# Weights of pairs 2 to 7 read earlier, a load ring that grows in three steps, and half-column filling in a 512-token decoder layer

## The chip, the cores and the metric

The kernel runs on the 8 cores of one Trainium2 chip. Each core computes the last 64 of the 512 tokens it is given (a core's own window of the sequence), and nothing is exchanged between cores. The metric is the device time in microseconds of the slowest core. The kernel before takes 1108.34 us (median of 3 runs, 1107.85 to 1109.93).

## The reference

One decoder layer: RMSNorm; one wide projection `w_in`; a sliding-window attention branch; an RWKV-7 branch, which is a scan over the tokens; sigmoid gates that merge both; an output projection; a SwiGLU FFN; a final RMSNorm. Cut to what matters here:

```
p = rms_norm(x) @ w_in
q, k_att, v_att, rw, gate_a, gate_b = split(p)
rw = rw + (previous_token(rw) - rw) * mu               # r, k, v (1024 wide each), dw, da, dg
decay = exp(-exp(-softplus(-(decay_bias + tanh(dw) @ decay_up)) - 0.5))
a = sigmoid(iclr_bias + da @ iclr_up); g = sigmoid(dg) @ gate_up
S = S * decay + (S @ -kk) (kk * a)^T + v k_mod^T; y = S r   # per head, token by token
merged = sigmoid(gate_a) * (y_attn @ w_branch_attn) + sigmoid(gate_b) * ((norm(y) + bonus) * g @ w_branch_rwkv)
x = x + merged @ w_out
x = x + (silu(h @ ffn_gate) * (h @ ffn_up)) @ ffn_down; return rms_norm(x)
```

Everything is fp32. A core reads all the weights, 470 slots of 512 KB, once.

## The kernel before

**Slots and tiles.** Weights come in slots (128 partitions x 1024 floats), which SyncE (SP) loads in one fixed order. A tile is a group of slots for one product. `k`, `v` and `low` tiles (2 slots) are products over all 512 tokens: VectorE, GpSimd and ScalarE split each slot into a high and a low part (`whi` by ScalarE at L622, `wlo` by GpSimd at L615), and TensorE does three matmuls for each of the 8 blocks of a slot (L1272 to L1274, one step of the list). `r` tiles are products over 66 tokens (L1267). Wide tiles (`gate`, `q`, `ba`, `bp`, `bb`, `out`, `fg`, `fu`, `fd`) have the core's 64 tokens as the stationary side and 512 weight columns as the moving side, two matmuls for a slot (L1257; `fd` is L1250). When a gate tile has ended, ScalarE copies its bank out (`leave_bank`, `token_major`, L622), TensorE turns and adds it (`sum_and_turn`, L1292), and ScalarE takes the sigmoid of that (L650).

**The scan.** Heads go in 8 pairs, 0 to 7. In pair p the triangular inverse of pair p is built while the token chain of pair p-1 runs and the preparation of pair p+1 is made. A pair opens with transposes (L1494, then L1497 and L1508), then come four chain steps (L1441 to L1473) and four levels of the inverse, 3 to 6. A level is: a first product (L1566 at levels 3 and 4, L1561 at 5, L1556 at 6), a copy by ScalarE (`W`, L622), a second product (L1592, L1592, L1587, L1582), a copy by VectorE into `Y` (L1193, L1193, L1200, L1202), and at levels 3 to 5 a turn of the blocks (L1085). The next level's first product waits for that copy. Between these VectorE makes the preparation of the next pair: sums at level 3, key at level 4 (and there the end of the previous pair's chain), norm at level 5 (a reciprocal, L978), the rest at level 6. ScalarE makes the root (L683) and the exponentials (L687 to L690) of the preparation after its fill calls of level 3, so ahead of the `W` copy of level 4.

**Filling.** TensorE's dense work (steps of the tiles) is put into the places of the scan by `Fill`: each place has a share, the pair's total cost is spread over the shares, and every engine runs the same list. A tile's sum is put in 1900 cost units after its last step. The list of a pair with the tiles v, gate, k, r is woven as `vggvgggkgggkrr`.

**The ring.** A load waits until the slot that was in its buffer is done (for split slots, until the low part is made). Up to slot 125 the ring has 6 buffers. When slot 126, the first of gate 6, is next, all `k`, `v` and `r` tiles are done, and the ring grows to 31 buffers over the space of the normalised input `H` and the parts (`sp.wait_ge(slot_done, LATE_SLOT)`). A load whose former slot is the first of `bb` (slot 170) waits for the end of the last pair. The pairs' tiles are:

```
pair 0..5: v(p+1), gate p, k(p+2), r(p+2)      14 slots each
pair 6:    v7, gate 6, gate 7                  18 slots
pair 7:    ba0..ba3, bp0                       19 slots
end:       bp1..bp3 (beside the last chain)     9 slots
late:      bb, out, fg, fu, fd                300 slots
```

## Time and profile before

| | |
|---|---|
| runs | 1108.34 us, median of 3 (1107.85 to 1109.93) |
| profiled execution | 1107.71 us; its span is 1105.0 us on core 0, the slowest (the others 1097.4 to 1103.1 us) |
| mean granted TensorE clock | 0.974 to 0.986 |
| busy share of the span | PE 82%, DVE 38%, ACT 22%, POOL 9% |
| weights and inputs read | 253.6 MB |

The span is the time from the first to the last instruction of a core; the 2.7 us between the profiled execution's time and its span are outside of it. PE is TensorE, PEld its weight loads, DVE VectorE, ACT ScalarE, POOL GpSimd, and SPq the queue of SyncE that issues the DMAs. PEclk 1.00 stands for 2.4 GHz and 0.50 for 1.2 GHz.

### The profile page before, as it was taken

How to read it: one execution, taken by the hardware profiler on the slowest of the kernel's cores; microseconds unless marked ns; L12 is line 12 of the kernel's file. 1: busy time of each engine (PE TensorE's matmuls, PEld its weight loads, DVE VectorE, ACT ScalarE, POOL GpSimd, SP SyncE). 2: the span in 40 equal slices, each digit the busy share in tenths (PEclk: the TensorE clock that was granted, in tenths of full speed). 3: DMA queues.
4: the chain of work that ended last, by engine and by line, in shares of the span. 5: the costliest groups of instructions: out<-in, count | busy, mean ns of one | idle time of the engine just before them, and what ended most of it. 6: DMA issues, size and time to landing. Idle time of an engine off the chain costs nothing.

```text
span 1105.0 us, 17792 instructions; the slowest of 8 cores (1097.4 to 1105.0 us)
## 1 busy us (share of the span) xinstructions
PE 906.4 (82%) x7566; PEld 459.0 (42%) x7566; DVE 419.8 (38%) x772; ACT 239.3 (22%) x462; POOL 100.2 (9%) x50
## 2 busy tenths in 40 slices
PE   2698799999999999999989897666766667667675
PEld 1383576757576666657544431111111111111112
DVE  6930377667675867667656321000000000000002
ACT  6311323243343424243322301000000000000010
POOL 5400320111110211111000000000000000000000
PEclk9899899999999999999999999999999999999998
DMA  8358534434243434244499999999999999999993
GB/s 260 98 180 247 179 133 141 135 113 147 88 147 115 160 115 149 90 141 135 130 332 324 325 320 333 328 328 322 333 329 317 333 328 328 330 327 332 314 340 114
DMA packets 72382, 255.31 MB, mean 231 GB/s; under 512 B 8304, under 2 KB 9584, under 8 KB 72304
## 3 DMA queue, kind: packets, MB, share of 16 engines
q1 hardware_dynamic: 72304, 254.19, 71.2%
q8 instruction: 59, 0.97, 0.4%
q14 instruction: 19, 0.16, 0.1%
HBM read 253.63 MB, written 0.52 MB: 230 GB/s over the span
## 4 chain that ended last, share of the span: by engine, by line
PE 48%; DMA 40%; DVE 6%; ACT 2%; DVEq 1%; issue 1%; POOL 0%; SPq 0%; ACTq 0%
DMA raw<-w_slots 40%; PE bank L1257 10%; PE bank L1272 7%; PE bank L1274 5%; PE bank L1273 5%; PE bank L1267 3%; PE bank L1566 2%; PE bank L1592 2%; DVE H L1015 1%; DVEq L846 1%; PE bank L1292 1%; PE bank L1452 1%; PE bank L1441 1%; PE bank L1556 1%; PE bank L1342 1%
## 5 line engine op out<-in xcount | busy, mean ns | idle before, releaser
L1257 PE MATMUL bank<-raw,H 128*64 128x512 f32 x704 | 189.8, 616 | 85.5 <-DMA raw<-w_slots 82.5
L1272 PE MATMUL bank<-H,whi 128*128 128x512 f32 x272 | 127.2, 468 | 30.4 <-DVE wlo L851 13.6
L1257 PEld LDWEIGHTS bank<-raw,H 128*64 128x64 f32 x704 | 35.5, 134 | 229.6 <-DMA raw<-w_slots 192.4
L1250 PE MATMUL bank<-raw,G 128*64 128x512 f32 x352 | 94.9, 616 | 42.1 <-DMA raw<-w_slots 41.4
L615 POOL TENSOR_TENSOR wlo<-raw,whi 128x1024 fp32r<-128x1024 f32 x32 | 79.0, 2473 | 396.7 <-ACT whi L622 396.7
L1273 PE MATMUL bank<-H,whi 128*128 128x512 f32 x272 | 109.3, 402 | 0.0
L1274 PE MATMUL bank<-H,wlo 128*128 128x512 f32 x272 | 109.2, 402 | 0.0
L622 ACT ACTIVATE token_major<-bank 128x512 f32<-128x512 f32 x38 | 22.7, 597 | 386.6 <-PE bank L1257 386.6
L927 DVE TENSOR_TENSOR gate_n<-bank,rstd 128x256 f32<-128x256 f32 x11 | 4.7, 425 | 234.5 <-PE bank L1292 234.4
L1257 PE MATMUL bank<-raw,H_own 128*64 128x512 f32 x320 | 80.8, 617 | 6.0 <-DMA raw<-w_slots 6.0
L1272 PEld LDWEIGHTS bank<-H,whi 128*128 128x128 f32 x272 | 52.4, 193 | 56.7 <-issue 20.7
L1250 PEld LDWEIGHTS bank<-raw,G 128*64 128x64 f32 x352 | 17.7, 134 | 111.6 <-DMA raw<-w_slots 95.0
L1274 PEld LDWEIGHTS bank<-H,wlo 128*128 128x128 f32 x272 | 52.5, 193 | 12.4
L931 DVE TENSOR_TENSOR hid<-bank,rstd 128x256 f32<-128x256 f32 x11 | 4.7, 425 | 136.3 <-PE bank L1292 136.3
L1273 PEld LDWEIGHTS bank<-H,whi 128*128 128x128 f32 x272 | 53.1, 195 | 6.9 <-issue 1.4
L1292 PEld LDWEIGHTS bank<-cst,token_major 128*64 128x64 f32 x768 | 29.3, 139 | 30.3 <-issue 17.6
L622 ACT ACTIVATE whi<-raw 128x1024 fp32r<-128x1024 f32 x34 | 35.6, 1051 | 17.9 <-DMA raw<-w_slots 10.0
L1257 PEld LDWEIGHTS bank<-raw,H_own 128*64 128x64 f32 x320 | 19.0, 138 | 44.4 <-issue 29.0
L1292 PE MATMUL bank<-cst,token_major 128*64 128x64 f32 x768 | 31.7, 226 | 6.8 <-ACT token_major L622 6.8
L622 ACT ACTIVATE W<-bank 64x256 f32<-64x256 f32 (+2 forms) x56 | 22.8, 408 | 56.1 <-PE bank L1566 42.1
L1085 DVE STREAM_TRANSPOSE Yt<-Y 128x1024 f32<-128x1024 f32 x24 | 29.9, 1245 | 2.9
L1257 PE MATMUL bank<-raw,M 128*64 128x512 f32 x128 | 28.8, 595 | 2.0 <-DMA raw<-w_slots 1.9
(243 smaller groups left out, 1131.2 us busy)
## 6 DMA issues: line engine op xcount, KB each, us to landing
raw<-w_slots SPq DMA_DIRECT2D x470, 512.0 KB, 18.9
X<-xT SPq DMA_DIRECT2D x8, 512.0 KB, 13.0
ups<-w_ups SPq DMA_DIRECT2D x8, 192.0 KB, 7.5
cst<-consts SPq DMA_DIRECT2D x1, 512.0 KB, 13.8
resid<-x_own SPq DMA_DIRECT2D x1, 512.0 KB, 19.7
out<-final SPq DMA_DIRECT2D x2, 256.0 KB, 2.2
...
```

Of the source, the lines that this page charges most:

```text
L615: G.tensor_tensor(wlo[part][:], raw[RAW_AT[SPLIT_SLOTS[i]]][:], whi[part][:].bitcast(f32), SUB).then_inc(lo_pool, 1)
L622: return A.activation(dst, src, ACT.Copy, scale=scale)
L1085: V.transpose(Yt[:].rearrange("p u n -> p (u n)"), Y[:].rearrange("p u n -> p (u n)")).then_inc(yt_turned, 1)
L1250: return PE.matmul(down_acc[c][heads[e], :], G2[t.index % 2][:, k, :], columns, start=t.index == 0 and k < 2, stop=t.index == NF - 1 and k ...
L1257: return PE.matmul(dense[BANK[s.tile]][heads[k_at % 2], :], tokens, columns, start=k_at < 2, stop=k_at >= t.slots * WM_K - 2)
L1267: done = PE.matmul(bank[half, 0:t.width], raw[RAW_AT[s.slot]][:, at:at + P][:, half], tokens[:, s.k, :], start=s.tile_start, stop=s.tile_end)
L1272: PE.matmul(bank[:], hi, H[:, s.k, 0, :], start=s.tile_start, stop=False)
L1273: PE.matmul(bank[:], hi, H[:, s.k, 1, :], start=False, stop=False)
L1274: return PE.matmul(bank[:], lo, H[:, s.k, 0, :], start=False, stop=s.tile_end)
L1292: done = PE.matmul(sum_out(s)[half, i * OWN:(i + 1) * OWN], token_major[s % 2][:, i * P:(i + 1) * P][:, half], stacked, start=True, stop=True)
L1566: done = PE.matmul(bank[diag, u * QUARTER:(u + 1) * QUARTER] .rearrange("p (g n) -> p g n", n=1 << level), Ln[diag, u, diag], second_halve ...
L1592: done = PE.matmul(bank[diag, u * QUARTER:(u + 1) * QUARTER], Yt[diag, u, diag], W1[diag, u, 0:QUARTER], start=True, stop=True)
```

## The change

The tiles of the pairs are listed by hand. All k, v and r tiles are done in pairs 0 to 4, with one gate tile in each; pair 5 then has gates 5 and 6, pair 6 gate 7, ba0 and ba1, pair 7 ba2, ba3 and bp0. To make that possible three `v` and four `r` buffers stand where there was one and two, and several buffers share space or lose their double (`rhs`, `utok`). The early ring has 5 buffers instead of 6; it grows to 25 buffers when slot 118 (the first of pair 5) is next, to 30 with the first slot of pair 7 and to 38 with the first of "end". The second step waits for the preparation of the last pair, the third for its last level. In pairs 5 to 7 and "end" a wide slot is done as two steps of 256 columns instead of one of 512. The up-projections of the last pair get a buffer of their own, loaded when the ring grows.

```diff
-RAW_RING, RAW_RING_LATE, PART_RING = 6, 31, 2
+RINGS = (5, 25, 30, 38)
+RAW_RING, PART_RING = RINGS[0], 2
-PAIR_GATES = [1, 1, 1, 1, 1, 1, 2, 0]
-BA_PAIR, EARLY_PAIRS = 7, 6
-WOVEN = "vggvgggkgggkrr"
+PAIR_TILES = ["v1 g0 k2 r2", "v2 g1 k3 v3 r3", "v4 g2 k4 r4", "v5 g3 k5 k6 r5", "v6 g4 v7 k7 r6 r7",
+              "g5 g6", "g7 a0 a1", "a2 a3 b0", "b1 b2 b3"]
+PAIR_WEAVE = ["01101112111233", "0110111211123344", "01101112111233", "0110111211123344", "011011121112334455",
+              "", "", ""]
+OPEN_PAIR = 5
+EARLY_PAIRS = 6
-LATE_SLOT = FIRST_SLOT[TILE_AT["gate", 6]]
+LATE_SLOT = SLOT_AT[STREAM[OPEN_PAIR][0]]
+GROWTH = [LATE_SLOT + RINGS[0], SLOT_AT[STREAM[PAIRS - 1][0]] + RINGS[1], SLOT_AT[STREAM["end"][0]] + RINGS[2]]
...
+HALF_STEPS = [*range(OPEN_PAIR, PAIRS), "end"]
+        parts = 2 if t.wide and phase in HALF_STEPS else 1
-        cost = 950.0 if t.wide else {T_SEQ: 700.0, KEYS: 330.0, SHIFTED: 125.0}[t.width]
+        cost = 950.0 / parts if t.wide else {T_SEQ: 700.0, KEYS: 330.0, SHIFTED: 125.0}[t.width]
...
+    waiting = collections.deque(range(RINGS[0]))
     for n in range(N_SLOTS):
-        b = n % short if n < start else (n - start + start % short) % long
+        if n in GROWTH:
+            stage = GROWTH.index(n)
+            waiting.extendleft(reversed(range(RINGS[stage], RINGS[stage + 1])))
+        b = waiting.popleft()
+        waiting.append(b)
...
             for n in range(LATE_SLOT, N_SLOTS):
-                if RAW_AT[n] == RAW_RING and RAW_USE[n] == 0:
+                if RAW_AT[n] == RINGS[0] and RAW_USE[n] == 0:
                     sp.wait_ge(slot_done, LATE_SLOT)
-                if RAW_AT[n] == raw_over_prep and RAW_USE[n] == 0:
+                    sp.dma_start(last_ups[:], w_ups[PAIRS - 1]).then_inc(last_ups_loaded, 16)
+                if RAW_AT[n] == over_shape and RAW_USE[n] == 0:
                     sp.wait_ge(shaped, len(SHAPED))
-                    sp.wait_ge(bonus_read, PAIRS)
+                if RAW_AT[n] == RINGS[1] and RAW_USE[n] == 0:
                     sp.wait_ge(prep_ready, PAIRS)
                     sp.wait_ge(gateup_read, PAIRS)
+                if RAW_AT[n] == RINGS[2] and RAW_USE[n] == 0:
+                    sp.wait_ge(bonus_read, PAIRS)
+                    sp.wait_ge(level_ready, PAIRS * (LEVELS - BASE_LEVELS))
+                    sp.wait_ge(y_fin, PAIRS - 1)
...
-                    "v": lambda: (cp[:, t.index, C_MUV:C_MUV + 1], vbuf[:]),
-                    "r": lambda: (cp[:, t.index, C_MUR:C_MUR + 1], rbuf[t.index % 2][:]),
+                    "v": lambda: (cp[:, t.index, C_MUV:C_MUV + 1], vbuf[t.index % 3][:]),
+                    "r": lambda: (cp[:, t.index, C_MUR:C_MUR + 1], rbuf[t.index % 4][:]),
...
-                return PE.matmul(dense[BANK[s.tile]][heads[k_at % 2], :], tokens, columns, start=k_at < 2,
-                                 stop=k_at >= t.slots * WM_K - 2)
+                return PE.matmul(dense[BANK[s.tile]][heads[k_at % 2], part], tokens, columns,
+                                 start=k_at < 2 and s.columns[0] == 0, stop=k_at >= t.slots * WM_K - 2,
+                                 skip_group_check=True)
```

How the instructions move is told by the order of each engine's program. In it L1257 of before is L1290 of after (wide slots), L1566 is L1606, L1592 is L1632, L1351 is L1391, L1292 is L1326; on ScalarE L622 is L654, L650 is L682, L683 is L715 and L687 is L719.

TensorE in pair 6 of before, from the first product of level 3 (L1566) on; L1351 is the norm product of the preparation:

```order
L1566 MATMUL bank<-Y_109,Ln 64x32 x16
L1351 MATMUL bank<-kap,cst 128x512
L1257 MATMUL bank<-raw_60,H_own 64x512 x2
L1257 MATMUL bank<-raw_61,H_own 64x512 x2
L1592 MATMUL bank<-W_113,Yt 64x32 x16
L1257 MATMUL bank<-raw_62,H_own 64x512 x2
L1257 MATMUL bank<-raw_63,H_own 64x512 x2
L1566 MATMUL bank<-Y_109,Ln 64x32 x16
L1257 MATMUL bank<-raw_156,H_own 64x512 x2
L1257 MATMUL bank<-raw_157,H_own 64x512 x2
L1592 MATMUL bank<-W_113,Yt 64x32 x16
```

The same place in pair 5 of after:

```order
L1606 MATMUL bank<-Y_109,Ln 64x32 x16
L1391 MATMUL bank<-kap,cst 128x512
L1290 MATMUL bank<-raw_161,H_own 64x256 x4
L1632 MATMUL bank<-W_100,Yt 64x32 x16
L1290 MATMUL bank<-raw_162,H_own 64x256 x4
L1326 MATMUL bank<-cst,token_major_54 64x64 x8
L1606 MATMUL bank<-Y_109,Ln 64x32 x16
L1290 MATMUL bank<-raw_163,H_own 64x256 x4
L1632 MATMUL bank<-W_100,Yt 64x32 x16
```

Between the products of levels 3 and 4 stands one wide slot where there were two, and the sum of a gate tile (L1326) now stands ahead of the first product of level 4. In before that sum is in level 5 (in pairs 0 to 5 behind its second product). In pairs 1, 3 and 4 of after, which have more steps behind the gate, the sum stands ahead of level 4's first product too; pair 2 is as before.

ScalarE in pair 6 of before, from the `W` copy of level 3 to that of level 5 and the sigmoid:

```order
L622 ACTIVATE W_113<-bank 64x8x32 x2
L683 ACTIVATE bvec<-bank 128x512
L687 ACT_TABLE_LOAD
L687 ACTIVATE grow<-csum 128x512
L688 ACTIVATE zn_qown_95<-zn_qown_95 128x512
L689 ACTIVATE a_own<-csum 128x64
L690 ACTIVATE carry_104<-carry_104 128x3
L622 ACTIVATE W_113<-bank 64x8x32 x2
L622 ACTIVATE token_major_53<-bank,rstd_col 128x512
L622 ACTIVATE W_113<-bank 32x8x32 x2
L650 ACT_TABLE_LOAD
L650 ACTIVATE gate_b<-bank 128x256
```

The same engine in pair 5 of after, from the `W` copy of level 3 to that of level 4:

```order
L654 ACTIVATE W_100<-bank 64x8x32 x2
L682 ACT_TABLE_LOAD
L682 ACTIVATE gate_b<-bank 128x256
L715 ACT_TABLE_LOAD
L715 ACTIVATE bvec<-bank 128x512
L719 ACT_TABLE_LOAD
L719 ACTIVATE grow<-csum 128x512
L720 ACTIVATE zn_qown_97<-zn_qown_97 128x512
L721 ACTIVATE a_own<-csum 128x64
L722 ACTIVATE carry_128<-carry_128 128x3
L654 ACTIVATE W_100<-bank 64x8x32 x2
```

The sigmoid of a gate and a table load of its own have moved ahead of the root, which needs another table load, and all of it is ahead of level 4's `W` copy. Pairs 1, 3, 4, 5 and 6 of after have this piece.

SyncE of after where the ring grows first and then for the second time; raw_158 is the first of the new buffers, raw_178 the 26th buffer:

```order
L571 DMA raw_60<-w_slots 128x1024 [waits slot_done]
L611 DMA last_ups<-w_ups 128x384 [waits slot_done]
L571 DMA raw_158<-w_slots 128x1024
...
L571 DMA raw_177<-w_slots 128x1024 [waits shaped]
L571 DMA raw_61<-w_slots 128x1024 [waits slot_done]
...
L571 DMA raw_159<-w_slots 128x1024 [waits slot_done]
L571 DMA raw_178<-w_slots 128x1024 [waits gateup_read,prep_ready]
```

The 20 loads from raw_158 to raw_177 go out together; from raw_61 on each waits for the slot 25 places ahead of it.

## Rows read from the trace of the kernel before

**Rows 1.** The page: DMA busy tenths in 40 slices; shares of the chain that ended last.

```profile
DMA  8358534434243434244499999999999999999993
...
PE 48%; DMA 40%; DVE 6%; ACT 2%; DVEq 1%; issue 1%; POOL 0%; SPq 0%; ACTq 0%
```

**Rows 2.** Windows (stretch, its length, busy us of five engines, PEclk, DMA share, GB/s).

```profile
450.60:510.30 59.70, 58.87 (x630) 39.12 (x626) 40.41 (x77) 22.35 (x43) 11.50 (x5) 1.00 0.38 128
510.30:570.20 59.90, 54.45 (x566) 31.56 (x562) 38.04 (x77) 18.45 (x40) 0.68 (x1) 0.97 0.62 195
570.20:614.10 43.90, 40.15 (x559) 23.54 (x557) 23.13 (x54) 12.75 (x30) 0.00 (x0) 1.00 1.00 326
540.50:1085.30 544.80, 406.32 (x2756) 125.44 (x2754) 73.86 (x162) 53.95 (x111) 0.00 (x0) 1.00 0.99 326
...
1085.30:1105.00 19.70, 9.75 (x54) 5.09 (x54) 8.08 (x13) 2.48 (x5) 0.00 (x0) 0.81 0.12 46
```

**Rows 3.** Waits of the DMA queue, 505 to 545 us (total, times, longest).

```profile
SPq L546 <- PE bank L1274: 27.0, 1, 27.0
```

**Rows 4.** Timeline of SP, 530 to 545 us, and a window behind it.

```profile
538.75 6.27 SPq L546 DMA_DIRECT2D raw<-w_slots  x10
...
540.00:544.00 4.00, 4.00 (x46) 1.79 (x42) 3.61 (x10) 2.01 (x4) 0.00 (x0) 1.00 0.93 335
```

**Rows 5.** Timeline of PE (start, us, what): tile v0's first step, the r tile behind.

```profile
124.01 0.75 PE L1272 MATMUL bank<-H,whi 128*128 128x512 f32 x1
...
135.38 2.09 PE L1267 MATMUL bank<-H_own,raw 128*64 128x66 f32 x64
```

**Rows 6.** Timeline of PE, pair 6: norm product, two wide slots, second product.

```profile
541.57 1.12 PE L1351 MATMUL bank<-kap,cst 128*128 128x512 f32 x2
542.63 1.94 PE L1257 MATMUL bank<-raw,H_own 128*64 128x512 f32 x8
544.49 1.12 PE L1592 MATMUL bank<-W,Yt 64*64 64x32 f32 x32
```

**Rows 7.** Timeline of PE, pair 7: level 3's first product.

```profile
593.46 1.12 PE L1566 MATMUL bank<-Y,Ln 64*64 64x32 f32 x32
```

**Rows 8.** Timeline of ACT, pairs 5 and 6.

```profile
497.93 1.28 ACT L650 ACT_TABLE_LOAD   x1
501.28 0.38 ACT L650 ACTIVATE gate_b<-bank 128x256 f32<-128x256 f32 x1 [2.06 <-PE bank L1292]
...
542.73 0.60 ACT L683 ACTIVATE bvec<-bank 128x512 f32<-128x512 f32 x1 [0.28 <-PE bank L1351]
543.35 1.28 ACT L687 ACT_TABLE_LOAD   x1
544.64 0.63 ACT L687 ACTIVATE grow<-csum 128x512 f32<-128x512 f32 x1
545.85 0.19 ACT L690 ACTIVATE carry<-carry 128x3 f32<-128x3 f32 x1
548.58 0.77 ACT L622 ACTIVATE W<-bank 64x256 f32<-64x256 f32 x2 [2.55 <-PE bank L1566]
```

**Rows 9.** Timeline of DVE, pair 6, levels 4 and 5.

```profile
551.50 0.89 DVE L1193 COPY_PREDICATED Y<-masks,bank 64x256 f32<-64x256 uint8 x2 [0.52 <-PE bank L1592]
...
554.14 3.35 DVE L978 RECIPROCAL bvec<-bvec 128x512 f32<-128x512 f32 x1
```

**Rows 10.** Timeline of PE, pair 6, level 6.

```profile
559.34 0.63 PE L1552 MATMUL bank<-cst,Y 64*64 64x64 f32 x8 [1.48 <-DVEq L1203]
...
561.25 4.44 PE L1257 MATMUL bank<-raw,H_own 128*64 128x512 f32 x12
565.63 1.14 PE L1582 MATMUL bank<-W,Yt 64*64 64x64 f32 x16
```

**Rows 11.** Window over these wide slots.

```profile
560.00:564.00 4.00, 4.00 (x32) 2.07 (x34) 2.38 (x6) 1.18 (x2) 0.00 (x0) 0.69 1.01 324
```

**Rows 12.** Timeline of PE: the burst of six slots as the q tiles begin.

```profile
91.48 5.37 PE L1257 MATMUL bank<-raw,H_own 128*64 128x512 f32 x24
```

More of the change, by code:

```diff
@@ L17 @@
 from typing import NamedTuple
+import collections
+import itertools
 import math
@@ L100 @@
     cost: float
+    columns: tuple = (0, WIDE)
 def _ws(name, i, width=T_SEQ):
@@ L152, with _stream @@
 TILE_AT = {(t.name, t.index): m for m, t in enumerate(TILES)}
[L154 to L166 removed]
+def _stream(name, tiles):
+    weave = PAIR_WEAVE[name] if name in range(PAIRS) else ""
+    if not weave:
+        return [(TILE_AT[t.name, t.index], s) for t in tiles for s in range(t.slots)]
+    left = [iter(range(t.slots)) for t in tiles]
+    order = [(TILE_AT[tiles[int(c)].name, tiles[int(c)].index], next(left[int(c)])) for c in weave]
+    assert len(order) == sum(t.slots for t in tiles)
+    return order
+STREAM = {name: _stream(name, tiles) for name, tiles in PHASES.items()}
 SLOTS = [x for slots in STREAM.values() for x in slots]
@@ L399, in build_layer @@
     mask_stage = att("mask_stage", [N_MASK])
+    tail = Arena(nc, max(att.at, start.at))
+    H_keys = tail("H_keys", [KD, KEYS])
     late = Arena(nc, keep.at)
-    raw_over_prep = RAW_RING + (H_end - late.at) // (4 * SLOT)
-    raw += [late(f"raw{s}", [SLOT]) for s in range(RAW_RING, RAW_RING_LATE)]
-    merge_tmp = late("merge_tmp", [TPG, OWN])
-    assert late.at <= free_end
-    after = Arena(nc, late.at)
+    last_ups = late("last_ups", [3, P])
+    ring_ends = []
+    for s in range(RINGS[0], RINGS[-1]):
+        raw.append(late(f"raw{s}", [SLOT]))
+        ring_ends.append(late.at)
+    over_shape = RINGS[0] + sum(end <= H_end for end in ring_ends)
+    assert [RINGS[0] + sum(end <= x for end in ring_ends) for x in (shape_end, prep_free)] == [*RINGS[1:3]]
+    assert late.at <= pair_free
+    after = Arena(nc, nc.sbuf_usable_end // 64 * 64 - AFTER_BYTES)
+    assert late.at <= after.at
     last = Arena(nc, after.at)
@@ L415, in build_layer @@
     final = after("final", [KD, OWN])
-    assert att.at + 4 * (N_MASK) <= nc.sbuf_usable_end
-    assert max(rw.at, att.at, start.at, after.at) <= nc.sbuf_usable_end
+    assert max(rw.at, tail.at, after.at) <= nc.sbuf_usable_end
     with ExitStack() as ctx:
@@ L1323, in step @@
                     pe.wait_ge(h_lo, s.k + 1)
-                if s.k % (WM_K if t.wide else WS_K) == 0:
+                if s.k % (WM_K if t.wide else WS_K) == 0 and s.columns[0] == 0:
                     if s.slot in SPLIT_AT:
```

140 lines of the change are left out of this document (68 added, 72 removed).

## The prediction

> **What bounds the kernel now.** I read the page's DMA line first [rows 1]: busy three to five tenths up to the middle, then nines to the end. The windows give the numbers [rows 2]. From 540.5 to 1085.3 us the DMA engines are busy 0.99 of the time at 326 GB/s, while PE is busy 406 of 545 us. In this stretch SP's queue moves slots 132 to 469 and the residual, 339 loads of 512 KB in 544.8 us, 1.607 us each. Behind it stand 19.7 us of tail. So the span is 540.5 + 339 x 1.607 + 19.7 = 1105.0 us, and the end is set by the moment at which a given number of loads is in, as long as the DMA never runs dry after it. Ahead of it PE is the bound: pair 5 takes 59.70 us with PE busy 58.87 and the DMA at 0.38. The DMA queue waited 27.0 us for PE to finish slot 125, the last of v7 [rows 3]; it issued at 538.75 and the DMA was full at about 540.5 [rows 4], 1.75 us later. The question is therefore when the loads may run ahead, and how far.
>
> **Pairs 1 to 4 get longer.** They take over v3, k6 and v7 with r7. A k or v tile is 16 steps: the row of v0 starts at 124.01 and the r tile behind it at 135.38, 11.37 us with a slow first step; I take 11.2, and 2.0 for an r tile [rows 5]. PE is full there, so nothing hides it: 3 x 11.2 + 2.0 = 35.6 us.
>
> **The early ring of 5.** The q tiles are bound by the DMA; they start with a burst of six ready slots (24 records in 5.37 us [rows 12]). With 5 buffers one slot fewer is ready: 1.6 us. The bounds are 0 and two slots, 3.2 us. In the pairs a load needs about 4 us, and the slot five places ahead is always done earlier than that: 0.
>
> **The sigmoid ahead of the exponentials.** This is what only the order of the engines tells. The sum of the gate tile now stands ahead of level 4's first product, and on ACT the sigmoid, a table load and the root stand ahead of the exponentials and of level 4's `W` copy. From the end of the sum: sigmoid 0.38, load 1.28, root 0.60, load 1.28, the four exponentials 545.85 + 0.19 - 544.64 = 1.40, `W` copy 0.77 [rows 8], with hand-overs 5.85 us. The sigmoid's own load costs nothing, since such a load runs ahead of the wait: it stood at 497.93 and the sigmoid then waited 2.06 us. Beside the 5.85 us PE has the first product (1.06) and its fill. In pairs 1 and 3 the fill is four steps, 3.05 us: 1.7 us of waiting each. In pair 4 two more steps stand between, 0.1 us. Together 3.5 us, bounds 0 and 8.
>
> The Trainium skill, "ScalarE: Activation LUTs", section "What ACT_TABLE_LOAD costs", puts a switch of table set at about 2.66 us, a drain included, and its section on table sets tells one to batch by set, which speaks against this change. The row shows 1.28 us, with the exponential 1.29 us behind the load's start, so here the load alone counts. By the page's figure as an estimate each of the chains would be 2.8 us longer, some 11 us in all; the trace speaks against that, and the sum does without it.
>
> So pair 5 starts at 450.6 + 35.6 + 1.6 + 3.5 = 491.3 us, and the DMA is full from 493.0, with slots 0 to 121 in. That is 47.5 us earlier than before, with 10 slots more to bring.
>
> **Pairs 5 and 6.** They lose v and k steps and keep 16 wide slots each, so the scan's own waits come out. The front of a pair, from its transposes to level 3, is 593.46 - 570.20 = 23.3 us in pair 7 of before [rows 2, 7], with 10 slots and a sum in it. After has 8, and the preparation's two products: 23.3 - 1.9 - 0.6 + 1.1 + 0.1 = 22.0 us (pair 6: 22.4, with half a slot more). Level 3: first product 1.06, norm product 1.06, slot 0.93, second product 1.06 (two slots take 544.49 - 542.63 = 1.86 [rows 6]), slot 0.93, sum 0.6: 5.65 us (5.2 in pair 6). Then the 5.85 us, of which PE fills 1.98, so that 3.9 us are waiting; the second product 1.06 and 0.1. Then DVE: from its copy of level 4 at 551.50 to level 6's first product at 559.34 are 7.84 us, with the reciprocal of 3.35 in them [rows 9, 10]; PE had 1.48 us to wait there and now, with two slots instead of four beside it, 2.8. Level 6 and the end: products and gate 1.9, slots 1.4, product 1.06, half a slot 0.45, bank copy 0.75, table load 1.28, sigmoid 0.38, and the bonus product behind them 0.85: 8.05 us. Pair 6 ends with ba tiles, which need no sigmoid, so 6.8. Pair 5: 22.0 + 5.65 + 5.85 + 1.16 + 7.84 + 8.05 = 50.5 us. Pair 6: 22.4 + 5.2 + 5.85 + 1.16 + 7.84 + 6.8 = 49.2 us.
>
> **Pair 7.** 43.9 us before [rows 2] with 19 slots, 11 after: 8 x 0.93 = 7.4 us of fill gone, of which the chain's hand-overs take back 2.1 (PE already idled 3.75 us of the 43.9). 38.6 us.
>
> **TensorE's clock.** After the wait of 1.48 us the granted clock is 0.69 over 560 to 564 us, so partly at 1.2 GHz, and three slots take 565.63 - 561.25 = 4.38 us instead of 2.8 [rows 10, 11]: 1.6 us. After has waits of 3.9 and 2.8 us in each of pairs 5 and 6. Part of a slow stretch lies under DVE's work. I charge 2.2 us a pair and 0.2 for pair 7, 4.6 us; the bounds are 0 (waits elsewhere, as in pair 7, left the clock at 1.00) and 12.
>
> The Trainium skill, "TensorE: Matmul & The Clock Gate", section "What's actually happening", says that the slow clock is the default and activity releases it; the row after 1.48 us of waiting agrees. It gives no other sum than the row does, but speaks for the slower rival below.
>
> Pair 7 then ends at 491.3 + 50.5 + 49.2 + 38.6 + 4.6 = 634.2 us; before it was 614.1.
>
> **The ring runs dry.** From 493.0 on the DMA brings 0.622 slots per us and pairs 5 and 6 free 16 in about 51 us, 0.31. The ring of 25 is 21 slots ahead at the start, so it is used up after 21 / 0.31 = 67 us, at 560 us. Then loads come only as slots are freed, until pair 7 brings five more buffers, which last 15 us. When pair 7 ends the slots up to 189 are in, however early the ring had opened: slot 190 needs slot 160, the last of pair 7. From there (0.5 us on) 280 slots and the residual follow at full rate: 634.2 + 0.5 + 281 x 1.607 + 19.7 = 1106.0 us of span. Check with before: at 614.1 us 132 + 73.6 / 1.607 = 177.8 slots were in. So after is 12 slots, 19.6 us, ahead at this point and reaches it 20.1 us later, and 0.5 of hand-over comes on top. Slot 208 needs the end of the last chain, 16.5 us on, when 200 are in: no stop. The lead of PE's backlog (30 slots at 0.93 against 1.607 us) is worked off long before the end.
>
> **The rest.** Half-column steps: 52 slots with four matmuls of 256 columns for two of 512. No row has that form; the nearest is 512 columns, 0.93 us a slot, and I bound a slot by 0.1 us less and 0.1 more, 5 us either way if all of it were on the path. I take 0: they fit the gaps of the chain better and cost a hand-over. The waits of the second and third growth are for things done by then, 0 to 1.6 us, taken 0. More v and r buffers and single `rhs` and `utok`: their readers are done in PE's own order, 0. `last_ups` at the opening: 0, at most 0.6 of DMA. Outside the span 2.7 us: 1108.7 us against the profiled 1107.7, and the median of before is 0.6 above that. I forecast 1109 us, no change.
>
> **Rivals.**
> Slower: the chain of pairs 5 and 6 is longer than my sum. The slow clock stays over all of levels 4 to 6, where waits are 3.9 and 2.8 us, and what I read from a full clock doubles: 5 to 6 us a pair instead of 2.2. For it: a wait of 1.48 us was enough once. Against: pair 7 of before was 91% busy and undisturbed. Pair 7 ends at 640, span 1112, time 1114 us. It decides from 1.2 us above my end of pair 7.
> Faster, small: the waits hide each other; the clock keeps up, the early pairs lose nothing by the sigmoid. Pair 7 ends at 634.2 - 4.6 - 3.5 = 626.1: 1100.6 us. For it: ACT has room (22 of 60 us busy). Against: its program order is fixed.
> Faster, as the opening alone would give: the DMA never dry, 493.0 + 349 x 1.607 + 19.7 = 1073.5, time 1076 us. Pair 7 would have to end by 602 us, three pairs in 111 us; PE alone has about 40 us of work in each of pairs 5 and 6.
>
> **Chances.** No change 0.37, slower 0.33, small gain 0.26, large gain 0.04. About 0.2% (2.2 us) is what a measurement of this kernel can tell from no change. Faster 0.30, same 0.37, slower 0.33. The likeliest case alone spans 1106 to 1111. The range of 8 in 10 reaches to both sides, 1099 to 1118.
>
> **What would show it.** Right: pair 5's transposes at 490 to 493 us; the DMA full at 493 and dry from about 560, again in the second half of pair 7, full from 634 on; in pairs 5 and 6 PE waiting some 4 us for `W` at level 4 behind two table loads, and 2 to 3 us for DVE at level 6; a PEclk under 1.00 in them; PE waits of 1 to 2 us at level 4 in pairs 1 and 3. Wrong: a pair 5 well under 49 or over 55 us, or a DMA share near 1 through pairs 6 and 7.

## The result and the profile after

The changed kernel takes 1125.1 us (median of 4 runs, 1123.27 to 1125.47) against 1108.09 us for the kernel before on the same chip: ratio 1.0146, 95% interval 1.0134 to 1.0158. It is slower by about 16 us, 1.5%, and outside the range of the forecast (1109, 1099 to 1118). Some executions of any kernel here fall into a slower state, in which the cores of one die show a lower clock; all ratios and times below leave those out. The page's slowest core is now core 7; below, a number from one core says which, and where cores differ the median of the eight is given.

From the page of the changed kernel: span, TensorE, granted clock, DMA, and the chain that ended last.

```profile
span 1123.2 us, 18217 instructions; the slowest of 8 cores (1110.0 to 1123.2 us)
PE 918.0 (82%) x7774; PEld 491.8 (44%) x7774; DVE 415.2 (37%) x772; ACT 250.5 (22%) x471; POOL 102.2 (9%) x50
PEclk9798798999999999999698989999999999999998
DMA  8268544544244431429985779999999999999994
PE 48%; DMA 35%; DVE 7%; ACT 5%; DVEq 2%; issue 1%; POOL 1%; SPq 0%; ACTq 0%
```

The DMA line answers to [rows 1]. The nines begin some 40 us earlier, break off to 8, 5, 7, 7 and come back at about 660 us: the ring ran dry, as forecast, and for longer. PEclk, nearly all nines before, has a 6 and two 8s there. ACT's share of the last chain went from 2 to 5%.

Windows on core 7 of the changed kernel, one per pair from pair 1 on, then from the start of the end chain to the end of the span (stretch, length, busy us of PE, PEld, DVE, ACT, POOL, PEclk, DMA share, GB/s).

```profile
220.20:296.80 76.60, 70.36 (x678) 49.32 (x674) 42.27 (x82) 24.41 (x45) 15.51 (x6) 0.98 0.39 113
296.80:356.50 59.70, 58.87 (x630) 39.12 (x626) 40.59 (x79) 22.56 (x43) 9.57 (x4) 1.00 0.42 128
356.50:433.10 76.60, 70.33 (x678) 49.28 (x674) 42.27 (x82) 24.41 (x45) 15.52 (x6) 0.98 0.39 113
433.10:506.10 73.00, 71.22 (x742) 50.10 (x738) 41.93 (x85) 24.79 (x45) 12.28 (x5) 1.00 0.36 120
506.10:561.50 55.40, 47.02 (x583) 30.88 (x579) 33.71 (x72) 22.18 (x43) 0.00 (x0) 0.85 0.99 318
561.50:614.00 52.50, 43.41 (x598) 28.86 (x595) 33.38 (x71) 19.74 (x41) 0.00 (x0) 0.93 0.66 219
614.00:655.30 41.30, 35.89 (x540) 24.80 (x539) 22.64 (x53) 11.55 (x28) 0.00 (x0) 0.92 0.68 206
655.30:1123.20 467.90, 345.56 (x1956) 99.90 (x1952) 39.71 (x87) 33.43 (x66) 0.00 (x0) 0.98 0.97 317
```

Before, a pair kept PE busy 58.87 of 59.70 us [rows 2]. Pair 2 still does. Pairs 1 and 3 leave 6.2 us idle, pair 5 8.4, pair 6 9.1, pair 7 5.4, and in the last three the clock is below full speed, so that even the busy time is stretched. The last line is the part of the argument that held: from the start of the end chain on, all cores need about the same (core 0: 645.9 to 1110.0, 464 us; core 7: 468). The core that starts the end chain late ends late. So the question is only why it starts at 652.5 us (median of the cores) where I had 634.2 and the kernel before 613.2.

Here the steps of the prediction stand against the starts of the pairs' first transposes, median of eight cores:

| stretch | predicted | measured |
|---|---|---|
| start of pair 0 | 160.0 | 161.4 |
| pair 0 | 53.4 | 56.2 |
| pairs 1 and 3, each | 72.6 | 76.6 |
| pair 2 | 59.7 | 59.7 |
| pair 4 | 73.0 | 73.0 |
| pair 5 | 52.7 | 55.4 |
| pair 6 | 51.4 | 52.6 |
| pair 7 | 38.8 | 41.5 |
| start of the end chain | 634.2 | 652.5 |

The 160.0 is the start on core 0 of the kernel before, 158.4, and 1.6; the median of its cores is 157.5. So 0.9 us of what follows is a slower core taken for the median.

Next, TensorE's waits on core 7, first in pair 5 (506.1 to 561.5 us), then in pair 6, then in pair 1 (what waits, for whom, us in total, times, longest).

```profile
PE bank L1632 <- ACT W L654: 3.8, 1, 3.8
PE bank L1492 <- ACT rhs L654: 1.4, 2, 1.1
PE bank L1405 <- ACT gbuf L654: 1.2, 1, 1.2
...
PE bank L1632 <- ACT W L654: 3.3, 1, 3.3
PE bank L1592 <- DVEq L1235: 2.7, 1, 2.7
PE bank L1492 <- ACT rhs L654: 1.8, 3, 1.1
...
PE bank L1306 <- POOL wlo L647: 2.1, 1, 2.1
PE bank L1632 <- ACT W L654: 1.8, 1, 1.8
PE bank L1592 <- DVEq L1235: 1.5, 1, 1.5
```

L1632 is the second product of levels 3 and 4, L1592 the product at the start of level 6 that waits for VectorE. The timeline shows the first of the waits. ScalarE in pair 5 of the changed kernel, core 7 (start, duration, operation), then TensorE in the same stretch and behind it.

```profile
534.28 0.38 ACT L682 ACTIVATE gate_b<-bank 128x256 f32<-128x256 f32 x1 [2.53 <-PE bank L1326]
534.68 1.28 ACT L715 ACT_TABLE_LOAD   x1
535.98 0.60 ACT L715 ACTIVATE bvec<-bank 128x512 f32<-128x512 f32 x1
536.60 1.28 ACT L719 ACT_TABLE_LOAD   x1
539.18 0.75 ACT L654 ACTIVATE W<-bank 64x256 f32<-64x256 f32 x2
...
535.22 1.08 PE L1290 MATMUL bank<-raw,H_own 128*64 128x256 f32 x8
540.08 1.92 PE L1632 MATMUL bank<-W,Yt 64*64 64x32 f32 x32 [3.78 <-ACT W L654]
541.93 1.97 PE L1290 MATMUL bank<-raw,H_own 128*64 128x256 f32 x8
545.49 1.98 PE L1290 MATMUL bank<-raw,H_own 128*64 128x256 f32 x8
```

This is the chain that the prediction worked out: sigmoid, load, root, load, exponentials, `W`, and then a wait of 3.78 us (forecast 3.9). Behind each of the two table loads the next operation starts 1.30 us after the load's start (534.68 and 535.98). What I had sized wrong is what comes behind the wait. The same eight records of a slot took 1.08 us ahead of the wait and 1.97 us behind it, and so on for the next 17 us, as the window over them says:

```profile
539.50:556.60 17.10, 16.52 (x164) 11.56 (x164) 10.35 (x14) 2.35 (x6) 0.00 (x0) 0.50 1.00 323
```

PEclk 0.50 is the lower of TensorE's two levels, 1.2 GHz. PE was busy 16.52 of 17.10 us, so at full speed this work would have taken some 8 us less in the matmuls alone, of which VectorE's part of levels 4 to 6 hides a share; the wait itself cost 3.8. The Trainium skill, "TensorE: Matmul & The Clock Gate", section "What's actually happening", says that the slow clock is the default and activity releases it. The trace agrees as to the fall behind the wait; the return came only at 556.6 us, though TensorE was hardly idle.

### The profile page after: what moved, and what is told of

Same layout as the page of the kernel before. It is cut to its first block, busy times and chain, and to the rows that moved or that the text cites. A ratio compares the mean times of both kernels' runs of the same rounds, so it can differ in the third digit from the quotient of the medians.

```text
span 1123.2 us, 18217 instructions; the slowest of 8 cores (1110.0 to 1123.2 us)
## 1 busy us (share of the span) xinstructions
PE 918.0 (82%) x7774; PEld 491.8 (44%) x7774; DVE 415.2 (37%) x772; ACT 250.5 (22%) x471; POOL 102.2 (9%) x50
## 4 chain that ended last, share of the span: by engine, by line
PE 48%; DMA 35%; DVE 7%; ACT 5%; DVEq 2%; issue 1%; POOL 1%; SPq 0%; ACTq 0%
DMA raw<-w_slots 34%; PE bank L1290 12%; PE bank L1306 6%; PE bank L1307 5%; PE bank L1308 5%; PE bank L1301 3%; PE bank L1632 2%; DVEq L878 1%; PE bank L1326 1%; DVE H L1047 1%; POOL wlo L647 1%; PE bank L1606 1%; PE bank L1596 1%; DVE bvec L1010 1%; PE bank L1492 1%
## 5 line engine op out<-in xcount | busy, mean ns | idle before, releaser
L1290 PE MATMUL bank<-raw,H 128*64 128x512 f32 x704 | 183.9, 612 | 72.5 <-DMA raw<-w_slots 71.6
L1290 PEld LDWEIGHTS bank<-raw,H 128*64 128x64 f32 x704 | 37.8, 135 | 208.0 <-DMA raw<-w_slots 168.6
L1283 PE MATMUL bank<-raw,G 128*64 128x512 f32 x352 | 96.5, 631 | 38.8 <-DMA raw<-w_slots 38.6
L654 ACT ACTIVATE token_major<-bank 128x512 f32<-128x512 f32 x38 | 22.7, 597 | 369.5 <-PE bank L1290 369.5
L1290 PE MATMUL bank<-raw,H_own 128*64 128x512 f32 (+1 forms) x416 | 91.5, 548 | 6.5 <-DMA raw<-w_slots 6.5
L1306 PEld LDWEIGHTS bank<-H,whi 128*128 128x128 f32 x272 | 54.1, 199 | 63.3 <-issue 26.7
L1307 PEld LDWEIGHTS bank<-H,whi 128*128 128x128 f32 x272 | 54.5, 200 | 9.0 <-issue 1.4
L1326 PEld LDWEIGHTS bank<-cst,token_major 128*64 128x64 f32 x768 | 31.2, 146 | 32.6 <-issue 17.2
L1290 PEld LDWEIGHTS bank<-raw,H_own 128*64 128x64 f32 x416 | 26.3, 148 | 36.4 <-issue 20.4
L654 ACT ACTIVATE whi<-raw 128x1024 fp32r<-128x1024 f32 x34 | 35.5, 1054 | 24.4 <-DMA raw<-w_slots 13.6
L1326 PE MATMUL bank<-cst,token_major 128*64 128x64 f32 x768 | 33.4, 233 | 7.9 <-ACT token_major L654 7.9
L1225 DVE COPY_PREDICATED Y<-masks,bank 64x256 f32<-64x256 uint8 x32 | 14.0, 436 | 60.8 <-PE bank L1632 60.3
L654 ACT ACTIVATE W<-bank 64x256 f32<-64x256 f32 (+2 forms) x56 | 22.7, 406 | 57.2 <-PE bank L1606 33.5
```

The costliest lines, as they stand in the source:

```text
L654: return A.activation(dst, src, ACT.Copy, scale=scale)
L1225: V.copy_predicated(second_halves(Y[heads[h], :, heads[h]], level), level_mask(level, h).unsqueeze(1).to_broadcast([HALF, UNITS, QUARTER]) ...
L1283: return PE.matmul(down_acc[c][heads[e], :], G2[t.index % 2][:, k, :], columns, start=t.index == 0 and k < 2, stop=t.index == NF - 1 and k ...
L1290: return PE.matmul(dense[BANK[s.tile]][heads[k_at % 2], part], tokens, columns, start=k_at < 2 and s.columns[0] == 0, stop=k_at >= t.slots ...
L1306: PE.matmul(bank[:], hi, H[:, s.k, 0, :], start=s.tile_start, stop=False)
L1307: PE.matmul(bank[:], hi, H[:, s.k, 1, :], start=False, stop=False)
```

## The experiments

Each run is compared with the kernel before in its own series. The medians of that kernel ran from 1099 to 1109 us from series to series, also between two series under the same chip number; so ratios are compared, not times. A large part of it is how long a load takes: from 700 to 1060 us the median core gets one every 1.604 us in the kernel before and 1.611 in the changed kernel, 1.597 in the run with pair 4's gate (before at 1109), and 1.578 in the last run with the late opening (before at 1099). All lengths of pairs and starts of the end chain are medians of the eight cores of the profiled execution. The wide slots in pairs 5 to 7 are counted wrongly in some expectations, as if every tile had eight: a gate tile has 8, an a tile (the attention half of the merge) 4 and a b tile 3. The changed kernel has 16, 16 and 11 in pairs 5, 6 and 7; the run with the gates in the open pairs 24, 28 and 15.

**The sigmoid behind the exponentials.** On ScalarE, in the first level of a pair:

```diff
+                    behind_exps[0] = level == BASE_LEVELS and more
                     fill("level_a", level - BASE_LEVELS)
                     fill("level_b", level - BASE_LEVELS)
+                    behind_exps[0] = False    # step() puts a sigmoid into held meanwhile
                     if level == BASE_LEVELS and more:
                         prep_root(p + 1)
                         prep_exps(p + 1)
+                        for m in held:
+                            use_sum(m)
+                        held.clear()
```

> The changed kernel, with one edit on ScalarE: in the first level of every pair the gate tiles' sigmoid no longer stands ahead of the next pair's root and exponentials, but right behind them. Theory A (the sigmoid and its two table loads delay everything behind them on ScalarE): pairs 1 and 3 fall from 76.6 to 72 to 74 us, pairs 5 and 6 by 2 to 4 us each, TensorE's 1.8, 3.8 and 3.3 us waits for ScalarE's copy of W at level 4 go; the end chain starts 8 to 16 us earlier and the span falls as much, to a time of 1110 to 1117. Rival B (the extra 4 us of pairs 1 and 3 are the wait for the low part of a split slot, or the longer list of products itself): the pairs keep their lengths within 1 us and the time stays at 1125 +- 2.

Measured: ratio 1.0068, 1.0048 to 1.0088. Pair 5 50.2 us instead of 55.4, pair 6 49.9 instead of 52.6, the end chain at 640.3 instead of 652.5. Theory A holds, but not where it said 72 to 74 for pairs 1 and 3: those are 76.3 and 74.9. Core 0 shows how two pairs with the same instructions come to differ. Windows of this run over its pairs 1 and 3, and over pair 5:

```profile
209.60:287.30 77.70, 73.26 (x678) 51.43 (x674) 42.27 (x81) 23.00 (x44) 15.53 (x6) 0.93 0.33 112
347.00:419.00 72.00, 68.66 (x678) 48.13 (x674) 43.67 (x82) 23.00 (x44) 14.44 (x6) 1.00 0.38 121
492.50:542.60 50.10, 42.55 (x582) 28.10 (x578) 33.73 (x72) 18.32 (x40) 0.00 (x0) 0.93 0.99 335
```

5.7 us apart, of which 1.1 are a longer wait (2.1 against 1.0 us, for GpSimd's low part of a split slot) and 4.6 the clock, 0.93 against 1.00. The same wait stands in pairs 1 and 3 of the changed kernel. GpSimd and TensorE on core 7 there, and the window behind the wait:

```profile
248.05 3.49 POOL L647 TENSOR_TENSOR wlo<-raw,whi 128x1024 fp32r<-128x1024 f32 x1 [15.32 <-ACT whi L654]
277.51 2.39 POOL L647 TENSOR_TENSOR wlo<-raw,whi 128x1024 fp32r<-128x1024 f32 x1 [10.92 <-ACT whi L654]
...
248.59 1.03 PE L1290 MATMUL bank<-raw,H_own 128*64 128x512 f32 x4
251.68 0.47 PE L1306 MATMUL bank<-H,whi 128*128 128x512 f32 x1 [2.06 <-POOL wlo L647]
...
251.00:255.00 4.00, 3.32 (x12) 2.48 (x13) 3.39 (x8) 0.31 (x1) 0.54 (x1) 0.72 0.98 296
```

A split is issued three slots ahead. Where these are gate slots, they are over in 3 us, less than the high part (1.06 us on ScalarE, here itself queued behind the decay's sigmoids) and the low part take together. So pair 1's 4.0 us over the forecast are made up of three things. The wait is 2.1. The clock behind it is about 1.5: pair 3 of core 6, where the wait was 0.9 and the clock 1.00, took 73.9 us with TensorE busy for 68.75, against 76.6 and 70.36 here. The third is a wait of 1.5 for VectorE at level 6, which the kernel before doesn't have in its pair 1 and I had at nothing; on core 0 it is missing, and TensorE is busy 1.5 longer instead, for the same 76.6. These come to 5.1, so the products themselves took about 1 less than I had added. The forecast 1.7 for the sigmoid (1.8 measured) was right and was already in the sum.

When the sigmoid moves, the wait of 1.8 goes but pair 1 gains little. The wait at level 6 stays at 1.5, and TensorE's busy time grows: 71.87 us on core 5 and 73.26 on core 0 of this run, at clocks of 0.96 and 0.93 over the pair, against 0.98 on core 7 of the changed kernel. Why the clock fell further on these cores is open.

**Whole steps.**

```diff
-HALF_STEPS = [*range(OPEN_PAIR, PAIRS), "end"]
+HALF_STEPS = []
```

> The changed kernel with filling steps of 512 columns everywhere, as the kernel before has them. Theory A (a half-column step costs, 0.545 us twice against 0.97 us for a whole one in the records, over 59 slots of pairs 5 to 7 and 9 of the end chain): pairs 5 to 7 together 3 to 7 us shorter, time 1118 to 1122. Rival B (finer steps save as much waiting as they cost): pairs 5 to 7 within 2 us, time 1123 to 1127.

Measured: ratio 1.0146, 1.0122 to 1.0170, as the changed kernel; the end chain at 653.2. Rival B as to the time, though not as to the pairs: two half steps take 1.09 us of PE where a whole one takes 0.97, but PE gets more than that back in shorter waits. Pairs 5 to 7 together take 149.3 us with halves and 153.2 without (pair 5 55.4 and 57.4), with the cores of this run between 147 and 156. The end chain is no later because pair 5 began 2.2 us earlier here, in a part that the edit doesn't touch. The prediction's 0 stands for the time, within the interval, and the half steps are a small gain in the pairs, not a cost.

**The ring of 5 alone**, in the kernel before.

```diff
-RAW_RING, RAW_RING_LATE, PART_RING = 6, 31, 2
+RAW_RING, RAW_RING_LATE, PART_RING = 5, 30, 2
```

> The kernel before with an early ring of 5 buffers instead of 6 and a late ring of 30 instead of 31 (one buffer fewer in each, as the memory is full). Theory A (the smaller early ring costs nothing once the pairs run; what it costs falls before pair 0): pair 0 starts 0 to 3 us later, pairs 0 to 5 keep 53.4 and 59.7 us, time 1108 to 1112. Rival B (the ring of 5 is what lengthens pairs 1, 3 and 4 and pair 0's start): pair 0 starts 4 to 8 us later and pairs 1 to 5 take 61 us or more, time 1118 or more.

Measured: ratio 1.0073, interval 1.0000 to 1.0147. Pair 0 starts at 159.9 (before 157.5) and takes 56.6 us (before 53.4), pairs 1 to 5 59.7 as ever, pair 6 58.2 (before 59.9); the end chain at 617.9 against 613.2. Theory A as to the place, between both as to the size: 2.4 us ahead of pair 0 and 3.2 in pair 0, where I had 1.6 and 0. In pair 0 on core 7 TensorE waited 3.6 us for VectorE's `Ln` (2.2 on core 0 of the kernel before), and was busy 1.6 us longer at a clock of 0.97 instead of 1.00; why, no run tells. The changed kernel takes as long in pair 0 (56.2) but starts it at 161.4, where the other runs with its early part start it at 158.4 to 159.7: some 2 us of its start belong to that execution. The time's interval is wide; the shift of the end chain, 4.7 us, is the better measure.

**The ring opened a pair later**, in the changed kernel.

```diff
-OPEN_PAIR = 5
+OPEN_PAIR = 6
-HALF_STEPS = [*range(OPEN_PAIR, PAIRS), "end"]
+HALF_STEPS = [*range(OPEN_PAIR - 1, PAIRS), "end"]
```

> The changed kernel with its ring opened to 25 slots from pair 6's first slot on, not from pair 5's: the tiles, their weave and the half-column steps are as in the changed kernel. Theory A (the ring runs dry in pairs 6 and 7 anyway, the end is the start of the end chain plus the time of the loads left behind a full ring): the end chain starts within 3 us of the changed kernel's, loads are at the full rate only from about 553 us on, and the time stays at 1121 to 1128. Rival B (each us of full rate counts): the 55 us of pair 5 at a rate of about 0.4 instead of 1.0 put the end off by 25 us or more, 1150.

Measured: ratio 1.0154, 1.0134 to 1.0174, against 1.0146. The end chain at 651.3. This is the cleanest result: the 55 us by which the ring opens sooner, the point of the change, are worth nothing in it, within the 0.2% of each interval. Windows over pairs 5, 6 and 7 of this run, core 7:

```profile
495.40:551.20 55.80, 47.42 (x582) 31.03 (x578) 33.72 (x72) 22.17 (x43) 0.00 (x0) 0.84 0.58 178
551.20:608.00 56.80, 50.40 (x597) 33.94 (x595) 33.34 (x71) 19.84 (x41) 0.00 (x0) 0.80 0.98 331
608.00:649.50 41.50, 36.09 (x538) 24.95 (x537) 22.66 (x53) 11.55 (x28) 0.00 (x0) 0.91 0.67 207
```

DMA shares 0.58, 0.98, 0.67 instead of 0.99, 0.66, 0.68: pair 6 now brings what pair 5 brought, and the ring is used up in pair 7 either way. A pair here takes 16, 16 and 11 slots where 55 us of full queues bring 34; how early the ring is full doesn't matter when it runs dry before the last pair ends.

**The gates in the open pairs.** If pairs 5 to 7 have too few products for both the loads and PE, gates should go there. On top of the kernel with the sigmoid behind:

```diff
-PAIR_TILES = ["v1 g0 k2 r2", "v2 g1 k3 v3 r3", "v4 g2 k4 r4", "v5 g3 k5 k6 r5", "v6 g4 v7 k7 r6 r7",
-              "g5 g6", "g7 a0 a1", "a2 a3 b0", "b1 b2 b3"]
+PAIR_TILES = ["v1 g0 k2 r2", "v2 k3 v3 r3", "v4 g1 k4 r4", "v5 k5 k6 r5", "v6 v7 k7 r6 r7",
+              "g2 g3 g4", "g5 g6 g7 a0", "a1 a2 a3 b0", "b1 b2 b3"]
... (the weave of pairs 1, 3 and 4, now without a gate, is left empty: tile after tile)
```

> The kernel of the run with the sigmoid behind the exponentials, and the gate tiles of pairs 1, 3 and 4 taken out of those pairs: pairs 0 and 2 keep one gate each, pair 5 has gates 2 to 4 (24 slots), pair 6 gates 5 to 7 and a0 (32), pair 7 a1 to a3 and b0; the tiles ahead of the end chain are the same. Theory A (a gate slot is 1.0 us of TensorE and 1.6 us of DMA, and pairs 5 to 7 have both to spare, TensorE 18 us of waits and the ring some 30 us dry): pairs 1, 3 and 4 lose 8 to 10 us each (more where the wait for the split slot and its slow clock go), pairs 5 to 7 grow by 15 to 24 us together, the end chain starts 3 to 15 us earlier than in that run (640.3, the median of the cores) and the end with it: ratio to before 0.993 to 1.004. Rival B (pairs 5 to 7 are bound by TensorE, so work moved there costs what it saves): the end chain at 640 +- 2, ratio 1.007. Rival C (with less time ahead of the open ring fewer slots are in, and the full rate becomes the bound): the end chain starts earlier but the span does not fall with it.

Measured: ratio 0.9938, 0.9918 to 0.9959: faster than the kernel before. The end chain at 622.4. Pairs 1 and 3 65.7 us, pair 4 70.0; pairs 5, 6 and 7 52.5, 54.0 and 39.9. Windows of core 0 over pairs 5, 6 and 7:

```profile
475.50:527.90 52.40, 47.89 (x664) 32.26 (x658) 33.77 (x72) 23.23 (x45) 0.00 (x0) 0.97 1.00 322
527.90:581.00 53.10, 49.79 (x710) 34.28 (x707) 33.04 (x69) 19.98 (x43) 0.00 (x0) 1.00 1.00 329
581.00:621.00 40.00, 37.14 (x591) 25.57 (x587) 23.00 (x54) 12.15 (x29) 0.00 (x0) 1.00 1.00 328
```

Pair 7 took 41.5 us with 11 slots and takes 39.9 with 15; pair 5 took 55.4 with 16 and takes 52.5 with 24. More work, less time: TensorE is idle for 4.5 us in pair 5 (8.4 on core 7 of the changed kernel) and 2.9 in pair 7 (5.4), and with the waits the half clock goes (PEclk 0.97, 1.00, 1.00 where the changed kernel had 0.85, 0.93, 0.92). The DMA is at 1.00 throughout.

**The same placement alone**, with the sigmoid where the changed kernel has it.

> The changed kernel with its gate tiles placed as in the run with the gates in the open pairs, and nothing else: the sigmoid stands ahead of the exponentials as in the changed kernel. Theory A (the placement of the gates is the larger part of what the change loses, the sigmoid's place is worth 5 us in pair 5 and 3 in pair 6): ratio to before 0.995 to 1.003, the end chain's start at 625 to 633. Rival B (with the queues full throughout, a few us of TensorE's waits in pairs 5 to 7 no longer reach the end): the end chain starts 5 to 8 us later than the 622.4 there, the ratio is 0.994 as there.

Measured: ratio 0.9929, 0.9909 to 0.9950, the end chain at 621.7. Rival B's ratio, but not for its reason, as the end chain isn't later at all. The order on ScalarE tells why. Pair 5 of this run, core 0:

```profile
503.59 0.38 ACT L681 ACTIVATE gate_a<-bank 128x256 f32<-128x256 f32 x1
504.33 0.77 ACT L653 ACTIVATE W<-bank 64x256 f32<-64x256 f32 x2 [0.36 <-PE bank L1605]
...
506.42 0.60 ACT L714 ACTIVATE bvec<-bank 128x512 f32<-128x512 f32 x1
...
510.82 0.77 ACT L653 ACTIVATE W<-bank 64x256 f32<-64x256 f32 x2 [1.10 <-PE bank L1605]
```

With three gates in pair 5 the sums fall at other places: one sigmoid stands ahead of level 3's `W` copy and the next behind level 4's, none between level 3's `W` and the root. That is so in every pair, so the edit of the run before never takes effect, and its operations on ScalarE follow each other in the same order as here. The two runs are one kernel in two series, and agree (0.9938 and 0.9929). On this core TensorE doesn't wait for `W` in pair 5 any more; its longest wait there is 1.5 us, for DVE.

So moving the gates turns 1.0146 into 0.9929, but it does more than one thing. It takes the sigmoid out of level 4's way, which by itself gave 1.0068. The step from there to 0.9938, 1.3%, is the work put into the open pairs, together with the wait for the low part, which has gone from pairs 1 and 3 with their gates (65.7 us at a clock of 1.00).

**Whole steps with that placement.** Edit as above.

> The kernel with the gates in the open pairs, with 512-column steps everywhere. With 75 slots in pairs 5 to 7 the 0.12 us that two half steps cost over one whole weighs 9 us, theory A: pairs 5 to 7 together 5 to 9 us shorter than with half steps, time 0.3 to 0.8% below it. Rival B (as in the changed kernel, where whole steps changed nothing: what is saved in TensorE's work is lost in longer waits): within 0.2%.

Measured: ratio 0.9941, 0.9922 to 0.9961. Rival B. Pair 7 is longer with whole steps (44.8 against 39.9 us) and pair 6 shorter (52.1 against 54.0); pairs 5 to 7 together take 150.5 against 146.5. Again the half steps save 4 us, and with the queues full these don't reach the end.

**One gate back in pair 4.**

```diff
+PAIR_TILES = ["v1 g0 k2 r2", "v2 k3 v3 r3", "v4 g1 k4 r4", "v5 k5 k6 r5", "v6 g2 v7 k7 r6 r7",
+              "g3 g4 g5", "g6 g7 a0 a1", "a2 a3 b0 b1", "b2 b3"]
... (pair 4's weave is that of the changed kernel again)
```

> The kernel with the gates in the open pairs, and one gate back in pair 4; what follows moves up (pair 5: gates 3 to 5, pair 6: gates 6, 7, a0, a1, pair 7: a2, a3, b0, b1, end: b2, b3). Theory A (with the gates in the open pairs the load queues are full from pair 5 to the end, so the end is their start plus 1.607 us for each load left; pair 4 has waits of 3.9 us and takes 73.0 us with a gate against 70.0 without): pair 5 starts 3 us later with 8 loads fewer left, 12.9 us, so the span falls by 5 to 10 us: ratio to before 0.985 to 0.990. Rival B (the ring runs dry again in pairs 5 to 7, or the end follows the end chain's start alone): the end chain starts 3 us later and the ratio is 0.994 to 0.999.

Measured: ratio 0.9871, 0.9845 to 0.9897, 1094.07 us against 1108.77: theory A, and the lowest ratio of the study. Pair 4 73.5 us, the end chain at 625.3, 3 us later, and yet the end is sooner. Now full queues are the bound, and a gate that costs a PE-bound pair 3.5 us takes 8 loads from them.

**And one in pair 3** (pairs 3 and 4 with g2 and g3, then "g4 g5 g6", "g7 a0 a1 a2", "a3 b0 b1 b2", "b3").

> As the run with pair 4's gate, and a gate in pair 3 too (16 loads fewer left when the queues fill than in the run with the gates in the open pairs). Theory A (full queues from pair 5 on): pair 3 grows from 65.7 to between 72.0 and 76.3 us, and 8 loads, 12.9 us, go from what is left: the span falls by another 2 to 6 us, ratio 0.980 to 0.988. Rival B (the end of the work in the pairs becomes the bound): the end chain starts 6 to 10 us later and the span does not fall.

Measured: ratio 0.9947, 0.9930 to 0.9965. Rival B, and more than it said: pair 3 76.2 us, the end chain at 637.0, 11.7 us later, and the span grows. With the gate the wait of 2.1 us for the low part is back in pair 3 (core 0); the pair is 10.5 us longer for eight slots. The DMA lines of the page, of the gates in the open pairs, of the gate in pair 4, and of this one:

```profile
DMA  8258633321234102159999999999999999999993
DMA  8257623421134113439999999999999999999994
DMA  9258544422244443529999889999999999999994
```

The first two have no gap from the opening on. In the third the 8s stand for pair 7, and the ring runs dry again.

**The late opening once more**, in the fastest kernel.

> The fastest kernel so far (gates in the open pairs, one back in pair 4) with its ring opened from pair 6's first slot on, not from pair 5's, as was done to the changed kernel before, where it changed nothing (1.0154 against 1.0146). Theory A (opening early is worth nothing where the products in the open pairs take too few slots, and its full worth where they take enough): pair 5 (52 us) runs with a ring of 5 at a DMA share of about 0.7 for its 24 slots (39 us of loads, 52 us long) and the 20 to 25 slots more that the queues would have brought are missing at the end; part of it comes back only if the ring otherwise ran full: the span rises by 8 to 25 us, ratio 0.995 to 1.010. Rival B (the end follows the start of the end chain whatever the ring does): the end chain starts at 625 +- 2 and the ratio stays at 0.985 to 0.990.

Measured: ratio 0.9958, 0.9945 to 0.9972, against 0.9871: 0.9% slower, the low end of theory A, with the end chain at 624.6, where it was. This rests on the ratios. The times are as good as equal, 1094.70 and 1094.07 us, but the kernel before took 1099.26 in this series and 1108.77 in the other, and a load 1.578 us against 1.597. Over some 290 loads from the end chain to the end, that is 5.5 us by which this series favours the late opening, whose span is all the same 2.0 us longer (medians of the cores, 1090.4 and 1088.4). So the loss is 7.5 us by the traces and 9.6 by the ratios, and the span no longer follows the end chain alone. Pair 5 of this run, core 0:

```profile
479.40:531.90 52.50, 48.02 (x665) 32.52 (x660) 33.80 (x72) 21.95 (x44) 0.00 (x0) 0.97 0.80 264
```

With a ring of five the 24 slots of pair 5 are brought at a share of 0.80; the 0.20 that are missing in 52.5 us are 10.5 us of DMA, about what is lost. Both kernels in one series would be the better comparison; none was run.

**A longer lead for the split**, on top of the kernel with the sigmoid behind, meant to take away the low part's wait.

```diff
-SPLIT_LEAD = 3
+SPLIT_LEAD = 4
```

> The kernel of the run with the sigmoid behind the exponentials, and a slot's split issued four slots ahead of its products and not three. Theory A (in pairs 1 and 3 the three gate slots between split and products take TensorE 3 us, less than the split's 1.06 us on ScalarE and 2.4 to 3.5 us on GpSimd; the 2.1 us wait and the half clock behind it are the rest of the 4 us): pairs 1 and 3 at 70 to 73.5 us on every core instead of 72.0 to 77.7, the end chain 3 to 8 us earlier than 640.3. Rival B (the wait is set by when ScalarE is free, not by the lead): the wait stays at 2.1 us, pairs 1 and 3 as they were.

Measured: ratio 1.0392, 1.0324 to 1.0461. Neither theory. Pairs 0 and 2 grew to 67.8 and 75.5 us. ScalarE's waits in pair 0 of core 0 have the cause in their first line:

```profile
ACT whi L654 <- DMA raw<-w_slots: 27.9, 4, 11.6
```

Four slots ahead in a ring of five, the slot is not in yet, and ScalarE, which works in order, waits for the load with `W` and the gate's copy behind it. The price of the low part's wait was therefore not isolated by an edit; what is shown is only how pairs with a longer and a shorter wait, and with and without a slow clock behind it, differ.

## Why the prediction was wrong

**What bounds, and the ring that runs dry: right.** On core 7 pair 5 began at 506.1 us and SP issued the first buffer beyond five at 506.98, in time with it:

```profile
506.49 0.45 SPq L611 DMA_DIRECT2D last_ups<-w_ups  x1
506.98 13.44 SPq L571 DMA_DIRECT2D raw<-w_slots  x14
...
580.00:622.00 42.00, 34.01 (x488) 24.23 (x488) 25.20 (x43) 16.23 (x33) 0.00 (x0) 0.92 0.58 180
```

The last row is a window of the same core in the dry stretch, DMA share 0.58; it was dry from about 575, where I had 560 with an opening at 493, and again in pair 7. From the end chain to the end it took 464 to 470 us, forecast 471.8. The large gain (1076) did not come, and the late opening shows why: the ring's lead is used up before pair 7 ends.

**Pairs 1 to 4: the 35.6 us were about right, what comes with them was not.** Pairs 2 and 4 are exact. Pairs 1 and 3 are 4.0 us longer each: the low part's wait of 2.1 us, about 1.5 of slow clock behind it, and 1.5 of waiting for VectorE at level 6, less about 1 that the products took below my 11.2 us a tile. I had counted the steps of a k or v tile as PE work only; the step that failed is "PE is full there", the largest miss of the sum. Which slots stand ahead of a split, and what ScalarE does just then, can be read in the order, and I didn't.

**The early ring: the term was mis-sized,** 1.6 us taken, 0 to 3.2 as bounds, "in the pairs 0"; the run with the ring of 5 alone shows 4.7 at the end chain, and 5.6 up to the end of pair 0, more than half of it in that pair.

**The sigmoid ahead of the exponentials: right in mechanism and in its waits** (3.9 forecast, 3.8 measured in pair 5 and 3.3 in pair 6; 1.7 and 1.8 in pair 1; 0.1 and 0.3 in pair 4). The wait of 2.8 for VectorE at level 6 came in pair 6 (2.7) and not in pair 5.

**TensorE's clock: the mechanism was right, the size not.** I took 2.2 us a pair from one stretch of three slots behind a wait of 1.48 us [rows 10, 11]. Pair 5 was 4.9 us over its length at full clock (50.5), pair 6 3.4, pair 7 2.9 over 38.6 where I had 0.2: 11.2 in all, within the bound of 12. These are remainders and not measured for themselves; the half steps, which save about 4 us over the three pairs, are in them, so that the clock may have cost more than the bound. The rival of the slower side, with the slow clock over levels 4 to 6, is what pair 5 shows; it put the end of pair 7 at 640 and not at 652, as it lacked the 8 us of pairs 1 and 3 and the 4 of the early ring.

**Fill taken away: too much gained by it in pair 7.** I took 7.4 us off for 8 slots and gave 2.1 back for hand-overs. The pair fell by 2.4 only, from 43.9 to 41.5, and with four slots put back it is 1.6 us shorter still. These are the same 2.9 us as above. The hand-overs were about right (idle 5.4 us, where the terms make 5.9); the busy time was not (35.9, where 40.15 less 7.4 makes 32.8), at a clock of 0.92 and with 11 slots in halves that cost 0.12 each.

**Half steps, growth, buffers, `last_ups`: 0 forecast.** For the half steps the time showed no change twice, while pairs 5 to 7 were 4 us shorter with them; the others were not tried apart.

In sum the 18.3 us by which the end chain came late are 8 in pairs 1 and 3, 4.2 up to the end of pair 0 (the ring of 5, with some 2 us of this execution's own), and 6.6 in pairs 5 to 7 (the medians add up to 0.5 more). The tail gave 4 back.
